# The two expert tables gathered as one 8 KB row, a ring of eight buffers, and the next selection behind the fourth dot product

## Chip, cores and metric

One core of a Trainium2 chip. The metric is the device time of one execution in microseconds (us); before the change the median of 3 runs is 4037.16 us (4031.67 to 4039.43).

## The reference

Two layers over 512 tokens of width 1024, all float32. Each layer has four mixers with a projection, a memory cross-attention, and the PEER expert retrieval, which is where the change acts. For every token and each of 8 heads PEER picks 16 of 16,384 experts, takes a dot product with each expert's row of `u_tab`, and sums the experts' rows of `v_tab` with the resulting coefficients.

```python
D_MODEL, SEQ, DEPTH = 1024, 512, 2
PEER_HEADS, PEER_NKEYS, PEER_TOPK = 8, 128, 16

def peer_ffn(h, w_query, sub_keys, u_tab, v_tab):
    def block(i):
        ...
        q = (hb @ w_query).reshape(bsz, PEER_BLOCK, PEER_HEADS, 2, half)
        s = jnp.einsum("bthpd,hpnd->bthpn", q, sub_keys)
        s1, i1 = lax.top_k(s[..., 0, :], PEER_TOPK)
        s2, i2 = lax.top_k(s[..., 1, :], PEER_TOPK)
        cand = (s1[..., :, None] + s2[..., None, :])      # 256 candidates
        cidx = (i1[..., :, None] * PEER_NKEYS + i2[..., None, :])
        ...
        top, pos = lax.top_k(cand, PEER_TOPK)
        eidx = jnp.take_along_axis(cidx, pos, axis=-1)
        gate = jax.nn.softmax(top, axis=-1)
        act = jax.nn.gelu(jnp.einsum("bthkd,btd->bthk", u_tab[eidx], hb))
        coef = gate * act
        return jnp.einsum("bthk,bthkd->btd", coef, v_tab[eidx])
```

## The kernel before

The 512 tokens lie in four tiles of 128, one token per partition. PEER runs 32 steps per layer, one for each tile and head; two steps (`par` 0 and 1) make one turn of the loop. In a step GpSimd issues 16 indirect DMAs for rows of u (a ring of 8 buffers of 4 KB per partition) and then 16 for rows of v (a ring of 16). VectorE takes the 16 dot products, ScalarE the gelu, VectorE the coefficients of all 16 experts at once, and then VectorE selects the experts of the next step. ScalarE makes a diagonal matrix from each coefficient (four buffers), and TensorE adds diagonal times v into two PSUM banks. A u buffer is free after its dot product, a v buffer after its matmuls; between the experts' matmuls TensorE computes the query and the scores of the step after next.

Of the kernel before, what the change touches and what calls it, by code (L numbers as in the profile page):

```python
# [21 lines left out]
ALU = mybir.AluOpType  # L22
# [1513 lines left out]
                v.inc(nc.vector.tensor_tensor(xs, xs, K.ps[:, u, :], ALU.add))  # L1536


RING_U, RING_V = 8, 16


def select_experts(K, v, dve, sc, S, idx, gate):
# [61 lines left out]
def peer(K, l, tmp, tmp2, tmp3):  # L1604
# [10 lines left out]
    w, skb = K.at(M_WB, ND, D), K.at(M_END, PH, 256)  # L1615
    h3 = tmp(NT, D)
    hs, ht = tmp(D), tmp(ND, P)
    ub = [tmp(D) for _ in range(RING_U)]
    vb = [tmp(D) for _ in range(RING_V)]
    S = Pack()  # L1620
    S.hot, S.cand, S.cidx = tmp2(2, PK, PK), tmp2(256), tmp2(256)
    S.s1, S.w1 = tmp2(2, PK), tmp2(NK)
# [65 lines left out]
    with nc.Block() as block:  # L1688
        @block.vector
        def _(dve):  # L1690
            v = Steps(K, "dve", dve)
            v.link(nc.vector.tensor_copy(K.row_base, K.con("base")[:, bass.ds(l, 1)]))

            for part, cs in enumerate(((0, 1), (1, NT))):
                if part:
                    dve.wait_ge(K.scored, 1)
                    v.link(nc.vector.tensor_copy(sc, K.ps[:, 6, 0:256]))
                    select_experts(K, v, dve, sc, S, idx[0], gate[0])
                    nc.vector.tensor_scalar(negm[0], gate[0][:, 0:1], -1.0, None, ALU.mult).then_inc(K.selected, 1)
                    dve.sem_inc(K.u_free, RING_U)  # L1700
                c = slice(*cs)
                dve.wait_ge(K.act_done, K.mark("act", ("ffn squares", part)))
                v.link(nc.vector.tensor_scalar(ssq[:, c], ssq[:, c], 1.0 / D, EPS, ALU.mult, ALU.add), ("ffn mean", part))
                dve.wait_ge(K.act_done, K.mark("act", ("ffn root", part)))
                v.link(nc.vector.reciprocal(rinv[:, c], rinv[:, c]))
                if part == 0:
                    nc.vector.scalar_tensor_tensor(hs, x[:, 0, :], rinv[:, 0:1], K.par("ffn_row"), ALU.mult, ALU.mult).then_inc(K.h_staged, 1)
                    continue
                for i in range(*cs):
                    v.inc(nc.vector.scalar_tensor_tensor(h3[:, i, :], x[:, i, :], rinv[:, i:i + 1], K.par("ffn_row"), ALU.mult, ALU.mult),  # L1710
                          ("ffn h", part))
            v.own()

            def body(c, turn, _, last):
                lv = LoopSteps(K, dve)
                for par in range(2):
                    for k in range(PK):
                        g = par * PK + k

                        dve.wait_ge(K.u_arrived[g % RING_U], (l * (NT * PAIRS) + turn) * (16 * 2 * PK // RING_U) + 16 * (g // RING_U + 1))  # L1720
                        nc.vector.scalar_tensor_tensor(ub[g % RING_U], ub[g % RING_U], 1.0, row(h3, c),  # L1721
                                                       ALU.mult, ALU.mult, accum_out=dots[:, k:k + 1]).then_inc(K.u_free, 1)

                    dve.wait_ge(K.soft_done, turn * 2 + par + 1)
                    lv.link(nc.vector.reciprocal(rden, den[par]))
                    dve.wait_ge(K.gelu_done, turn * 2 + par + 1)
                    nc.vector.scalar_tensor_tensor(coef[par], gl, rden, ex[par], ALU.mult, ALU.mult).then_inc(K.coef_done, 1)

                    dve.wait_ge(K.v_free, turn * 2 * PK + RING_V + par * PK)
                    dve.wait_ge(K.scored, turn * 2 + par + 2)  # L1730
                    lv.link(nc.vector.tensor_copy(sc, K.ps[:, 7 - par, 0:256]))
                    select_experts(K, lv, dve, sc, S, idx[1 - par], gate[1 - par])
                    nc.vector.tensor_scalar(negm[1 - par], gate[1 - par][:, 0:1], -1.0, None, ALU.mult).then_inc(K.selected, 1)
                lv.end_turn()

            over_turns(dve, body)

        @block.gpsimd
        def _(pool):
            with pool.Fori(0, NT * PAIRS) as turn:  # L1740
                for par in range(2):
                    pool.wait_ge(K.selected, turn * 2 + par + 1)
                    for k in range(PK):
                        g = par * PK + k
                        pool.wait_ge(K.u_free, turn * 2 * PK + g + 1)
                        pool.sem_inc(K.tick, 1)
                        pool.indirect_dma_start(ub[g % RING_U], None, K.dram["peer_u"],  # L1747
                                                bass.IndirectOffsetOnAxis(idx[par][:, k:k + 1], 0)
                                                ).then_inc(K.u_arrived[g % RING_U], 16)
                    for k in range(PK):  # L1750
                        g = par * PK + k
                        pool.wait_ge(K.v_free, turn * 2 * PK + g + 1)
                        pool.sem_inc(K.tick, 1)
                        pool.indirect_dma_start(vb[g % RING_V], None, K.dram["peer_v"],  # L1754
                                                bass.IndirectOffsetOnAxis(idx[par][:, k:k + 1], 0)
                                                ).then_inc(K.v_arrived[g % RING_V], 16)

        @block.scalar
        def _(act):
# [15 lines left out]
            def body(c, turn, _, last):  # L1775
                if last:
                    nc.scalar.activation(hs, row(h3, (c + 1) & (NT - 1)), ACT.Copy).then_inc(K.h_staged, 1)
                for par in range(2):
                    step = turn * 2 + par
                    act.wait_ge(K.selected, step + 1)  # L1780
                    nc.scalar.activation(ex[par], gate[par], ACT.Exp, bias=negm[par], accum_out=den[par]).then_inc(K.soft_done, 1)  # L1781
                    act.wait_ge(K.u_free, turn * 2 * PK + RING_U + (par + 1) * PK)
                    nc.scalar.activation(gl, dots, ACT.Gelu_apprx_tanh).then_inc(K.gelu_done, 1)  # L1783
                    act.wait_ge(K.coef_done, step + 1)
                    for k in range(PK):
                        g = par * PK + k
                        act.wait_ge(K.v_free, turn * 2 * PK + RING_V + g - 3)
                        nc.scalar.activation(diag[k % 4], ident, ACT.Copy, scale=coef[par][:, k:k + 1]).then_inc(K.diag_done, 1)  # L1788
                        if last and par == 0 and k == at_query - 2:
                            copy_ht(act, c + 1)  # L1790
                        if k == at_transpose - 1:
                            copy_q(act, step + AHEAD, par)
                        if k == at_score - 1:
                            copy_qt(act, step + AHEAD, par)

            def finish(c):
                act.wait_ge(K.v_free, c * PH * PK + RING_V + PH * PK)
                nc.scalar.activation(row(x, c), K.ps[:, 0:2, :].rearrange("p b n -> p (b n)"), ACT.Copy).then_inc(K.x_written, 1)

            over_turns(act, body, finish)  # L1800
# [2 lines left out]
        def _(pe):  # L1803
# [3 lines left out]
            for n in range(AHEAD):  # L1807
                query(pe, 0, None, n, n)
                transpose_q(pe, n, n)
                score(pe, n, n, n)  # L1810
            pe.sem_inc(K.v_free, RING_V)
            pe.sem_inc(K.x_written, 1)

            def body(c, turn, heads, last):
                if last:
                    transpose_h(pe, c + 1)
                for par in range(2):
                    for k in range(PK):
# [6 lines left out]
                        if k == at_score:  # L1825
                            score(pe, ahead, heads + par, par)
                        pe.wait_ge(K.diag_done, turn * 2 * PK + g + 1)
                        pe.wait_ge(K.v_arrived[g % RING_V], (l * (NT * PAIRS) + turn) * (16 * 2 * PK // RING_V) + 16 * (g // RING_V + 1))
                        for n in range(2):
                            done = nc.tensor.matmul(K.ps[:, n, :], diag[k % 4], vb[g % RING_V][:, n * 512:(n + 1) * 512],  # L1830
                                                    start=False, stop=True, skip_group_check=True)
                        done.then_inc(K.v_free, 1)

# [9 lines left out]
def program(nc, dram, marks):  # L1843
    K = Kernel(nc, dram, marks)
    K.ring_sem = [K.sem(f"ring{i}") for i in range(NSLOT)]
    K.w_sem, K.xw_sem, K.mem_sem, K.sk_sem, K.par_sem = (K.sem(n) for n in ("w_in_place", "xattn_w", "mem_in", "subkeys", "params"))
    K.u_free, K.v_free, K.selected, K.soft_done, K.gelu_done = (
        K.sem(n) for n in ("u_free", "v_free", "selected", "soft_done", "gelu_done"))
    K.coef_done, K.diag_done, K.x_written, K.chain, K.tick = (
        K.sem(n) for n in ("coef_done", "diag_done", "x_written", "chain", "tick"))  # L1850
    K.h_staged, K.h_transposed, K.ht_ready = (K.sem(n) for n in ("h_staged", "h_transposed", "ht_ready"))
    K.q_done, K.q_ready, K.qt_done, K.qt_ready, K.scored = (K.sem(n) for n in ("q_done", "q_ready", "qt_done", "qt_ready", "scored"))

    K.u_arrived = [nc.alloc_semaphore(f"u_arrived{i}") for i in range(RING_U)]
    K.v_arrived = [nc.alloc_semaphore(f"v_arrived{i}") for i in range(RING_V)]
    io = nc.alloc_semaphore("io")
    x = K.at(M_X, NT, D)
    K.sp8, K.al = K.at(M_SMALL, NT, 8), K.at(M_SMALL + 32, NT, 8)
# [48 lines left out]
def layouts(a):  # L1907
# [24 lines left out]
    for half in range(2):  # L1932
# [1 line left out]
    return {"x": a["x"], "mem": a["mem"], "constants": constants(), "params": np.ascontiguousarray(params),  # L1934
            "w_in": np.ascontiguousarray(packed), "w_out": a["w_out"], "xattn_wq": a["xattn_wq"], "xattn_wk": a["xattn_wk"],
            "xattn_wv": a["xattn_wv"], "xattn_wo": a["xattn_wo"], "peer_wq": a["peer_w_query"], "sub_keys": sub_keys,
            "peer_u": a["peer_u"].reshape(L * NE, D), "peer_v": a["peer_v"].reshape(L * NE, D)}


def build(nc, arrays, marks):  # L1940
# [17 lines left out]
```

## Time and profile before

| | before |
|---|---|
| time, median of 3 runs | 4037.16 us |
| span of the profiled execution | 4023.5 us |
| PE busy | 3170.5 us (79%) |
| DVE busy | 2566.6 us (64%) |
| ACT busy | 1044.5 us (26%) |
| POOL busy | 2011.4 us (50%) |
| software_dynamic DMA queue (the gathers) | 294912 packets, 1073.87 MB, 67.2% of 16 engines |

The span and the busy times are of one execution taken by the hardware profiler, 4023.5 us long; the median is of executions timed without it. PE is TensorE's matmuls, PEld its weight loads, DVE VectorE, ACT ScalarE, POOL GpSimd. Below is the span in 40 equal slices of about 100 us: the busy share in tenths, the granted clock of TensorE in tenths, the mean busy share of the DMA engines, and GB/s. The two stretches with DMA 9 are the PEER loops of the two layers.

```profile
PE   7988775787878787887889787758787877878787
DVE  1755735677676767677527457356767677776765
POOL 0000002777777777777600000037777777777775
PEclk9988887888988888888999888878888898889888
DMA  3100122999999999999821001239999999999998
GB/s 128 53 0 1 42 105 91 408 407 408 407 404 409 409 407 409 409 409 407 356 98 46 1 1 42 105 138 408 409 409 409 402 409 409 407 407 409 407 408 330
```

### The profile page before, as it was taken

What the parts mean: (1) busy time and instruction counts of PE and PEld (TensorE: products, weight loads), DVE (VectorE), ACT (ScalarE), POOL (GpSimd) and SP (SyncE); (2) the same over time, 40 slices, a digit from 0 to 9 for tenths busy, and PEclk for the clock granted to TensorE, in tenths of its full rate; (3) what the DMA queues carried; (4) which work ended last, traced back from release to release, by engine and by line L of the source; (5) the groups of instructions that cost most, each with busy time, mean ns of one, the idle gap of its engine ahead of it and who ended that gap; (6) DMA issues with size and microseconds to landing.
All of it is one profiled execution on the core that took longest, in us unless ns stands there. A gap on an engine that the chain in (4) does not pass through costs nothing. (4 is left out here: it accounts for less than half of the span.)

```text
span 4023.5 us, 40343 instructions
## 1 busy us (share of the span) xinstructions
PE 3170.5 (79%) x10524; PEld 1743.6 (43%) x10524; DVE 2566.6 (64%) x6022; ACT 1044.5 (26%) x2258; POOL 2011.4 (50%) x2052
## 2 busy tenths in 40 slices
PE   7988775787878787887889787758787877878787
PEld 5648453333334333333355484533343333334333
DVE  1755735677676767677527457356767677776765
ACT  2341222222222222222223413222222222222222
POOL 0000002777777777777600000037777777777775
PEclk9988887888988888888999888878888898889888
DMA  3100122999999999999821001239999999999998
GB/s 128 53 0 1 42 105 91 408 407 408 407 404 409 409 407 409 409 409 407 356 98 46 1 1 42 105 138 408 409 409 409 402 409 409 407 407 409 407 408 330
DMA packets 312005, 1138.90 MB, mean 283 GB/s; under 512 B 33520, under 2 KB 39664, under 8 KB 308720
## 3 DMA queue, kind: packets, MB, share of 16 engines
q0 software_dynamic: 294912, 1073.87, 67.2%
q1 hardware_dynamic: 17008, 63.92, 4.3%
q8 instruction: 50, 0.82, 0.1%
q14 instruction: 35, 0.29, 0.0%
HBM read 1135.56 MB, written 2.10 MB: 283 GB/s over the span
## 5 line engine op out<-in xcount | busy, mean ns | idle before, releaser
L1830 PE MATMUL ps<-arena 128*128 128x512 f32 x4096 | 1948.9, 631 | 594.1 <-ACT arena L1788 594.1
L1747 POOL DMA_INDIRECT arena<-in_peer_u,arena x1024 | 1030.9, 1007 | 1670.2 <-issue 977.7
L1721 DVE SCALAR_TENSOR_TENSOR arena<-arena 128x1024 f32<-128x1024 f32 x1024 | 1253.5, 1226 | 675.8 <-DMA arena<-in_peer_u,arena 630.7
L1830 PEld LDWEIGHTS ps<-arena 128*128 128x128 f32 x4096 | 815.1, 203 | 1614.9 <-issue 1573.9
L1754 POOL DMA_INDIRECT arena<-in_peer_v,arena x1024 | 980.3, 957 | 312.4 <-issue 291.4
L1788 ACT ACTIVATE arena<-arena 128x128 f32<-128x128 f32 x1024 | 391.2, 400 | 1180.6 <-PE ps L1830 1151.0
L420 PE MATMUL ps<-arena 128*128 128x512 f32 x448 | 196.8, 596 | 4.4 <-PEq L223 4.4
L1783 ACT ACTIVATE arena<-arena 128x16 f32<-128x16 f32 x64 | 13.9, 218 | 698.0 <-DVE arena L1721 698.0
L423 PE MATMUL ps<-arena 128*128 128x212 f32 (+3 forms) x768 | 165.5, 371 | 0.0
L423 PEld LDWEIGHTS ps<-arena 128*128 128x128 f32 x768 | 142.9, 190 | 21.7 <-issue 5.1
L1653 PEld LDWEIGHTS ps<-arena 128*128 128x128 f32 x1088 | 135.0, 196 | 34.2 <-issue 34.1
L1653 PE MATMUL ps<-arena 128*128 (+1 forms) x1088 | 135.9, 279 | 2.5 <-ACT arena L1669 2.5
L420 PEld LDWEIGHTS ps<-arena 128*128 128x128 f32 x448 | 85.1, 190 | 110.6 <-issue 110.0
L1240 PE MATMUL ps<-arena 128*128 128x512 f32 x192 | 89.6, 619 | 1.4 <-ACT arena L1215 1.4
L1781 ACT ACT_TABLE_LOAD x64 | 82.1, 1283 | 10.6 <-DVE arena L1710 8.8
L1721 DVE DVE_READ_ACCUMULATOR arena<-arena 128x1 f32 x1024 | 84.5, 83 | 0.0
L1783 ACT ACT_TABLE_LOAD x64 | 82.1, 1283 | 1.1
L270 PE MATMUL ps<-arena 128*128 128x128 f32 x160 | 26.4, 338 | 54.9 <-DVE arena L250 54.8
L1016 PE MATMUL ps<-arena 128*128 128x128 f32 x384 | 69.4, 275 | 0.0
L1003 PE MATMUL ps<-arena 128*128 128x128 f32 x448 | 57.6, 292 | 7.6 <-DVE arena L895 7.6
L1015 PE MATMUL ps<-arena 128*128 128x128 f32 x320 | 61.9, 275 | 0.0
L1082 ACT ACTIVATE arena<-ps 128x512 f32<-128x512 f32 x48 | 28.7, 599 | 122.1 <-PE ps L1003 122.1
(367 smaller groups left out, 3048.5 us busy)
## 6 DMA issues: line engine op xcount, KB each, us to landing
arena<-in_w_in SPq DMA_DIRECT2D x18, 1024.0 KB, 4.7
arena<-in_peer_u,arena POOLq DMA_INDIRECT x1024, 6.6
arena<-in_peer_v,arena POOLq DMA_INDIRECT x1024, 6.7
arena<-in_w_out SPq DMA_DIRECT2D x2, 4096.0 KB, 13.4
arena<-in_peer_wq SPq DMA_DIRECT2D x2, 4096.0 KB, 13.6
arena<-in_w_in SPq DMA_DIRECT2D x4, 848.0 KB, 9.7
arena<-in_w_in SPq DMA_DIRECT2D x2, 1120.0 KB, 5.1
arena<-in_w_in SPq DMA_DIRECT2D x2, 1040.0 KB, 5.5
```

Of the source, the lines that this page charges most:

```text
L420: last = nc.tensor.matmul(K.ps[0:m, b, :], ws[:, k, j * P:j * P + m], hT[:, k, :], start=(k == 0), stop=(k == ND - 1))
L423: last = nc.tensor.matmul(K.ps[:, b, 0:w], hT[:, k, j * P:(j + 1) * P], ws[:, k, :], start=(k == 0), stop=(k == ND - 1))
L1016: last = nc.tensor.matmul(K.ps[:, bank + 1, place], p1[:, m, :], tt[:, m, :], start=True, stop=True)
L1240: last = nc.tensor.matmul(K.ps[:, 6 + u % 2, :], yt[:, i, c * P:(c + 1) * P], w[:, k, half * 512:(half + 1) * 512], start=(i == 0), stop=( ...
L1653: last = nc.tensor.matmul(K.ps[:, 2 + par, 0:P], ht[:, k, :], w[:, k, bass.ds(head * P, P)], start=(k == 0), stop=(k == ND - 1))
L1721: nc.vector.scalar_tensor_tensor(ub[g % RING_U], ub[g % RING_U], 1.0, row(h3, c), ALU.mult, ALU.mult, accum_out=dots[:, k:k + 1]).then_inc ...
L1747: pool.indirect_dma_start(ub[g % RING_U], None, K.dram["peer_u"], bass.IndirectOffsetOnAxis(idx[par][:, k:k + 1], 0)).then_inc(K.u_arrived ...
L1754: pool.indirect_dma_start(vb[g % RING_V], None, K.dram["peer_v"], bass.IndirectOffsetOnAxis(idx[par][:, k:k + 1], 0)).then_inc(K.v_arrived ...
L1781: nc.scalar.activation(ex[par], gate[par], ACT.Exp, bias=negm[par], accum_out=den[par]).then_inc(K.soft_done, 1)
L1783: nc.scalar.activation(gl, dots, ACT.Gelu_apprx_tanh).then_inc(K.gelu_done, 1)
L1788: nc.scalar.activation(diag[k % 4], ident, ACT.Copy, scale=coef[par][:, k:k + 1]).then_inc(K.diag_done, 1)
L1830: done = nc.tensor.matmul(K.ps[:, n, :], diag[k % 4], vb[g % RING_V][:, n * 512:(n + 1) * 512], start=False, stop=True, skip_group_check=True)
```

## The change

The two tables lie side by side in memory, and one indirect DMA fetches an expert's u and v rows together, 8 KB. One ring of 8 such buffers takes the place of the two rings, and a buffer is free after its v half has gone through TensorE. The gelu and the coefficients are done for two experts at a time. The selection for the next step, which stood behind all 16 dot products and the coefficients, stands behind the fourth dot product. At the head of each turn VectorE waits for all matmuls of the turn before.

```diff
                 v.inc(nc.vector.tensor_tensor(xs, xs, K.ps[:, u, :], ALU.add))
 
 
-RING_U, RING_V = 8, 16
+RING = 8
+GROUP = 2
+GROUPS = PK // GROUP
+SELECT_AT = 3
 
 
 def select_experts(K, v, dve, sc, S, idx, gate):
...
     w, skb = K.at(M_WB, ND, D), K.at(M_END, PH, 256)
     h3 = tmp(NT, D)
     hs, ht = tmp(D), tmp(ND, P)
-    ub = [tmp(D) for _ in range(RING_U)]
-    vb = [tmp(D) for _ in range(RING_V)]
+    uv = [tmp(2, D) for _ in range(RING)]
+    ub = [b[:, 0, :] for b in uv]
+    vb = [b[:, 1, :] for b in uv]
     S = Pack()
     S.hot, S.cand, S.cidx = tmp2(2, PK, PK), tmp2(256), tmp2(256)
     S.s1, S.w1 = tmp2(2, PK), tmp2(NK)
...
                     v.link(nc.vector.tensor_copy(sc, K.ps[:, 6, 0:256]))
                     select_experts(K, v, dve, sc, S, idx[0], gate[0])
                     nc.vector.tensor_scalar(negm[0], gate[0][:, 0:1], -1.0, None, ALU.mult).then_inc(K.selected, 1)
-                    dve.sem_inc(K.u_free, RING_U)
                 c = slice(*cs)
                 dve.wait_ge(K.act_done, K.mark("act", ("ffn squares", part)))
                 v.link(nc.vector.tensor_scalar(ssq[:, c], ssq[:, c], 1.0 / D, EPS, ALU.mult, ALU.add), ("ffn mean", part))
...
 
             def body(c, turn, _, last):
                 lv = LoopSteps(K, dve)
+
+                def coefficients(par, q):
+                    cs = slice(q * GROUP, (q + 1) * GROUP)
+                    dve.wait_ge(K.gelu_done, turn * 2 * GROUPS + par * GROUPS + q + 1)
+                    nc.vector.scalar_tensor_tensor(coef[par][:, cs], gl[:, cs], rden, ex[par][:, cs],
+                                                   ALU.mult, ALU.mult).then_inc(K.coef_done, 1)
+
                 for par in range(2):
+                    dve.wait_ge(K.soft_done, turn * 2 + par + 1)
+                    lv.link(nc.vector.reciprocal(rden, den[par]))
+                    if par == 0:
+                        dve.wait_ge(K.v_free, turn * 2 * PK + RING)
                     for k in range(PK):
                         g = par * PK + k
 
-                        dve.wait_ge(K.u_arrived[g % RING_U], (l * (NT * PAIRS) + turn) * (16 * 2 * PK // RING_U) + 16 * (g // RING_U + 1))
-                        nc.vector.scalar_tensor_tensor(ub[g % RING_U], ub[g % RING_U], 1.0, row(h3, c),
-                                                       ALU.mult, ALU.mult, accum_out=dots[:, k:k + 1]).then_inc(K.u_free, 1)
-
-                    dve.wait_ge(K.soft_done, turn * 2 + par + 1)
-                    lv.link(nc.vector.reciprocal(rden, den[par]))
-                    dve.wait_ge(K.gelu_done, turn * 2 + par + 1)
-                    nc.vector.scalar_tensor_tensor(coef[par], gl, rden, ex[par], ALU.mult, ALU.mult).then_inc(K.coef_done, 1)
-
-                    dve.wait_ge(K.v_free, turn * 2 * PK + RING_V + par * PK)
-                    dve.wait_ge(K.scored, turn * 2 + par + 2)
-                    lv.link(nc.vector.tensor_copy(sc, K.ps[:, 7 - par, 0:256]))
-                    select_experts(K, lv, dve, sc, S, idx[1 - par], gate[1 - par])
-                    nc.vector.tensor_scalar(negm[1 - par], gate[1 - par][:, 0:1], -1.0, None, ALU.mult).then_inc(K.selected, 1)
+                        dve.wait_ge(K.uv_arrived[g % RING], (l * (NT * PAIRS) + turn) * (16 * 2 * PK // RING) + 16 * (g // RING + 1))
+                        nc.vector.scalar_tensor_tensor(ub[g % RING], ub[g % RING], 1.0, row(h3, c),
+                                                       ALU.mult, ALU.mult, accum_out=dots[:, k:k + 1]).then_inc(K.dotted, 1)
+                        if k == SELECT_AT:
+                            dve.wait_ge(K.scored, turn * 2 + par + 2)
+                            lv.link(nc.vector.tensor_copy(sc, K.ps[:, 7 - par, 0:256]))
+                            select_experts(K, lv, dve, sc, S, idx[1 - par], gate[1 - par])
+                            nc.vector.tensor_scalar(negm[1 - par], gate[1 - par][:, 0:1], -1.0, None, ALU.mult).then_inc(K.selected, 1)
+                        if k % GROUP == 0 and k:
+                            coefficients(par, k // GROUP - 1)
+                    coefficients(par, GROUPS - 1)
                 lv.end_turn()
 
             over_turns(dve, body)
...
                     pool.wait_ge(K.selected, turn * 2 + par + 1)
                     for k in range(PK):
                         g = par * PK + k
-                        pool.wait_ge(K.u_free, turn * 2 * PK + g + 1)
-                        pool.sem_inc(K.tick, 1)
-                        pool.indirect_dma_start(ub[g % RING_U], None, K.dram["peer_u"],
-                                                bass.IndirectOffsetOnAxis(idx[par][:, k:k + 1], 0)
-                                                ).then_inc(K.u_arrived[g % RING_U], 16)
-                    for k in range(PK):
-                        g = par * PK + k
                         pool.wait_ge(K.v_free, turn * 2 * PK + g + 1)
                         pool.sem_inc(K.tick, 1)
-                        pool.indirect_dma_start(vb[g % RING_V], None, K.dram["peer_v"],
+                        pool.indirect_dma_start(uv[g % RING].rearrange("p a d -> p (a d)"), None, K.dram["peer_uv"],
                                                 bass.IndirectOffsetOnAxis(idx[par][:, k:k + 1], 0)
-                                                ).then_inc(K.v_arrived[g % RING_V], 16)
+                                                ).then_inc(K.uv_arrived[g % RING], 16)
 
         @block.scalar
         def _(act):
...
                     step = turn * 2 + par
                     act.wait_ge(K.selected, step + 1)
                     nc.scalar.activation(ex[par], gate[par], ACT.Exp, bias=negm[par], accum_out=den[par]).then_inc(K.soft_done, 1)
-                    act.wait_ge(K.u_free, turn * 2 * PK + RING_U + (par + 1) * PK)
-                    nc.scalar.activation(gl, dots, ACT.Gelu_apprx_tanh).then_inc(K.gelu_done, 1)
-                    act.wait_ge(K.coef_done, step + 1)
                     for k in range(PK):
                         g = par * PK + k
-                        act.wait_ge(K.v_free, turn * 2 * PK + RING_V + g - 3)
+                        if k % GROUP == 0:
+                            cs = slice(k, k + GROUP)
+                            act.wait_ge(K.dotted, turn * 2 * PK + g + GROUP)
+                            nc.scalar.activation(gl[:, cs], dots[:, cs], ACT.Gelu_apprx_tanh).then_inc(K.gelu_done, 1)
+                            act.wait_ge(K.coef_done, turn * 2 * GROUPS + g // GROUP + 1)
+                        act.wait_ge(K.v_free, turn * 2 * PK + RING + g - 3)
                         nc.scalar.activation(diag[k % 4], ident, ACT.Copy, scale=coef[par][:, k:k + 1]).then_inc(K.diag_done, 1)
                         if last and par == 0 and k == at_query - 2:
                             copy_ht(act, c + 1)
...
                             copy_qt(act, step + AHEAD, par)
 
             def finish(c):
-                act.wait_ge(K.v_free, c * PH * PK + RING_V + PH * PK)
+                act.wait_ge(K.v_free, c * PH * PK + RING + PH * PK)
                 nc.scalar.activation(row(x, c), K.ps[:, 0:2, :].rearrange("p b n -> p (b n)"), ACT.Copy).then_inc(K.x_written, 1)
 
             over_turns(act, body, finish)
...
                 query(pe, 0, None, n, n)
                 transpose_q(pe, n, n)
                 score(pe, n, n, n)
-            pe.sem_inc(K.v_free, RING_V)
+            pe.sem_inc(K.v_free, RING)
             pe.sem_inc(K.x_written, 1)
 
             def body(c, turn, heads, last):
...
                         if k == at_score:
                             score(pe, ahead, heads + par, par)
                         pe.wait_ge(K.diag_done, turn * 2 * PK + g + 1)
-                        pe.wait_ge(K.v_arrived[g % RING_V], (l * (NT * PAIRS) + turn) * (16 * 2 * PK // RING_V) + 16 * (g // RING_V + 1))
                         for n in range(2):
-                            done = nc.tensor.matmul(K.ps[:, n, :], diag[k % 4], vb[g % RING_V][:, n * 512:(n + 1) * 512],
+                            done = nc.tensor.matmul(K.ps[:, n, :], diag[k % 4], vb[g % RING][:, n * 512:(n + 1) * 512],
                                                     start=False, stop=True, skip_group_check=True)
                         done.then_inc(K.v_free, 1)
 
...
     K = Kernel(nc, dram, marks)
     K.ring_sem = [K.sem(f"ring{i}") for i in range(NSLOT)]
     K.w_sem, K.xw_sem, K.mem_sem, K.sk_sem, K.par_sem = (K.sem(n) for n in ("w_in_place", "xattn_w", "mem_in", "subkeys", "params"))
-    K.u_free, K.v_free, K.selected, K.soft_done, K.gelu_done = (
-        K.sem(n) for n in ("u_free", "v_free", "selected", "soft_done", "gelu_done"))
+    K.dotted, K.v_free, K.selected, K.soft_done, K.gelu_done = (
+        K.sem(n) for n in ("dotted", "v_free", "selected", "soft_done", "gelu_done"))
     K.coef_done, K.diag_done, K.x_written, K.chain, K.tick = (
         K.sem(n) for n in ("coef_done", "diag_done", "x_written", "chain", "tick"))
     K.h_staged, K.h_transposed, K.ht_ready = (K.sem(n) for n in ("h_staged", "h_transposed", "ht_ready"))
     K.q_done, K.q_ready, K.qt_done, K.qt_ready, K.scored = (K.sem(n) for n in ("q_done", "q_ready", "qt_done", "qt_ready", "scored"))
 
-    K.u_arrived = [nc.alloc_semaphore(f"u_arrived{i}") for i in range(RING_U)]
-    K.v_arrived = [nc.alloc_semaphore(f"v_arrived{i}") for i in range(RING_V)]
+    K.uv_arrived = [nc.alloc_semaphore(f"uv_arrived{i}") for i in range(RING)]
     io = nc.alloc_semaphore("io")
     x = K.at(M_X, NT, D)
     K.sp8, K.al = K.at(M_SMALL, NT, 8), K.at(M_SMALL + 32, NT, 8)
...
     return {"x": a["x"], "mem": a["mem"], "constants": constants(), "params": np.ascontiguousarray(params),
             "w_in": np.ascontiguousarray(packed), "w_out": a["w_out"], "xattn_wq": a["xattn_wq"], "xattn_wk": a["xattn_wk"],
             "xattn_wv": a["xattn_wv"], "xattn_wo": a["xattn_wo"], "peer_wq": a["peer_w_query"], "sub_keys": sub_keys,
-            "peer_u": a["peer_u"].reshape(L * NE, D), "peer_v": a["peer_v"].reshape(L * NE, D)}
+            "peer_uv": np.concatenate([a["peer_u"].reshape(L * NE, D), a["peer_v"].reshape(L * NE, D)], 1)}
 
 
 def build(nc, arrays, marks):
```

## Rows read from the trace of the kernel before

**Rows 1.** Loop stretch: busy time and count per engine, PEclk, DMA share, GB/s; page part 6, us to landing.

```profile
1100.00:1500.00 400.00, 318.85 (x803) 147.94 (x802) 291.53 (x726) 97.53 (x226) 304.32 (x311) 0.87 1.02 407
...
arena<-in_peer_u,arena POOLq DMA_INDIRECT x1024, 6.6
```

**Rows 2.** Page part 5: busy us, mean ns, then idle before and its releaser.

```profile
L1721 DVE SCALAR_TENSOR_TENSOR arena<-arena 128x1024 f32<-128x1024 f32 x1024 | 1253.5, 1226 | 675.8 <-DMA arena<-in_peer_u,arena 630.7
```

**Rows 3.** Timeline: start, duration; selection (L1731 to L1733), diagonals (L1788) released by matmuls.

```profile
1200.55 0.42 DVE L1731 COPY arena<-ps 128x256 f32<-128x256 f32 x1
...
1205.11 0.40 ACT L1788 ACTIVATE arena<-arena 128x128 f32<-128x128 f32 x1 [3.14 <-PE ps L1830]
...
1208.06 0.40 ACT L1788 ACTIVATE arena<-arena 128x128 f32<-128x128 f32 x1 [2.55 <-PE ps L1830]
...
1209.78 0.40 ACT L1788 ACTIVATE arena<-arena 128x128 f32<-128x128 f32 x1 [1.32 <-PE ps L1830]
...
1210.59 0.15 DVE L1733 TENSOR_SCALAR arena<-arena 128x1 f32<-128x1 f32 x1
```

## The prediction

> In the PEER loop the old kernel is bound by its gathers: over 400 us the DMA share is 1.02 at 407 GB/s, and GpSimd makes 311 issues, one every 1.286 us [rows 1]. A step of 16 experts needs 32 of them, 41.2 us; 64 steps are 2,634 us of the 4,037. VectorE's dots (1.23 us) and selection have room beside that [rows 2].
>
> The change halves the issues and leaves the bytes. If the data rate sets the pace, a double gather lands every 2.57 us; larger rows may save up to 5% of this, an estimate. What it adds is a tighter ring: eight buffers, each held from issue until TensorE has used its v half, where u buffers came free at the dot.
>
> The selection takes 10.2 us (1200.55 to 1210.74) [rows 3]. It now stands after dot 4, and the coefficients of experts 3 and 4 come only after dot 5. So counted from the landing of gather 4, buffer 3 is free after dot 1.3 + selection 10.2 + dot 1.3 + coefficient and diagonal 0.9 + first matmuls 3.0 = 16.7 us; TensorE starts cold after about 9 us idle, and an expert then takes 2.95 us against 1.72 later [rows 3]. Only six gathers (5 to 10) can be outstanding, 6 x 2.57 = 15.4 us of transfer. The queue then stands empty 1.3 us, plus issue 1.3 and a start-up of 1 to 2 us, an estimate: about 4.2 us. The next cold expert, the query matmuls between, and VectorE's wait for an empty TensorE every second step add about 1.5. Less 1 for larger rows: net 4.7 us a step, 64 steps, +300 us. Ahead of and behind the loop nothing changes.
>
> The strongest way to the other side: GpSimd's 1.24 to 1.29 us per issue was the limit, and the DMA engines take 8 KB rows 6% faster; then 38.7 us a step with a bubble of 1.5 us makes 40.2, and 3,975 us.
>
> I forecast 4,330 us, range 4,110 to 4,460; faster by over 0.2%: 0.17, within 0.2%: 0.03, slower by over 0.2%: 0.80.

## Result and profile after

| | before | after |
|---|---|---|
| time, median of 4 runs | 4035.85 us | 4505.57 us |
| span of the profiled execution | 4023.5 us | 4500.4 us |
| packets of the gathers | 294912 | 147456 |
| bytes of the gathers | 1073.87 MB | 1073.81 MB |

The change makes the kernel slower: the ratio after to before is 1.1172 (95% interval 1.1151 to 1.1192), 470 us. In the first layer the gathers' issues ran from 674.47 to 1993.19 us before (1,318.7 us) and run from 677.63 to 2235.78 us after (1,558.2 us), 239.5 us more; in the second layer they take 242.5 us more. That is all of the loss: it lies in the PEER loop.

The page of the changed kernel has these lines for the span in 40 slices (of about 112 us), and for the costliest groups (busy us, mean ns, then idle before and its releaser):

```profile
PE   7987876677677777767789878667767776776776
DVE  2745536655665565566537455365566556556655
POOL 0000004333333333333300000033333333333332
PEclk9988888888888888888899878888888888888888
DMA  3100118888888888888821011288888888888887
GB/s 122 40 1 38 47 47 340 350 331 346 345 331 347 348 339 333 345 358 326 334 92 38 1 38 47 79 360 324 358 340 332 347 350 335 330 357 343 324 356 303
...
L1835 PE MATMUL ps<-arena 128*128 128x512 f32 x4096 | 2113.1, 667 | 900.0 <-ACT arena L1794 899.8
L1758 POOL DMA_INDIRECT arena<-in_peer_uv,arena x1024 | 1138.1, 1111 | 3337.4 <-PE ps L1835 1854.6
L1735 DVE SCALAR_TENSOR_TENSOR arena<-arena 128x1024 f32<-128x1024 f32 x1024 | 1235.5, 1222 | 963.8 <-DMA arena<-in_peer_uv,arena 892.9
...
arena<-in_peer_uv,arena POOLq DMA_INDIRECT x1024, 9.7
```

GpSimd issued without a rest before; now it waits 1,854.6 us for matmuls, that is, for a free buffer. No engine has a larger busy share than before, and TensorE's granted clock in the loop is about the same. The mean data rate has fallen from 407 GB/s [rows 1] to about 340. Over 900 us of the loop the table by stretch shows a DMA share of 0.85 where it was 1.02, with columns as in [rows 1]:

```profile
900.00:1800.00 900.00, 656.02 (x1574) 294.38 (x1573) 544.90 (x1458) 199.39 (x562) 327.14 (x295) 0.86 0.85 340
```

The DMA view of 1195 to 1295 us in the changed kernel, 40 slices of 2.5 us, shows where the missing rate is:

```profile
DMA  0028999999999999999500799999999999999980
GB/s 0 0 52 354 347 387 324 406 426 419 423 419 416 419 419 419 419 419 419 220 0 0 249 347 354 406 436 419 419 419 419 419 419 419 419 419 370 397 370 7
```

When it runs, the queue now runs a little faster than before: 419 GB/s, so 1,048,576 bytes take 2.50 us. But twice in a turn of two steps it stands empty. The timeline of the changed kernel around the first of these stretches (start, duration, engine, what; in brackets the idle time before):

```profile
1230.40 1.23 DVE L1735 SCALAR_TENSOR_TENSOR arena<-arena 128x1024 f32<-128x1024 f32 x1 [1.13 <-DMA arena<-in_peer_uv,arena]
1231.55 0.42 DVE L1739 COPY arena<-ps 128x256 f32<-128x256 f32 x1
...
1234.35 0.93 POOL L1758 DMA_INDIRECT arena<-in_peer_uv,arena  x1 [0.78 <-PE ps L1835]
...
1241.64 1.21 DVE L1735 SCALAR_TENSOR_TENSOR arena<-arena 128x1024 f32<-128x1024 f32 x1
1242.78 0.21 DVE L1723 SCALAR_TENSOR_TENSOR arena<-arena 128x2 f32<-128x2 f32 x1
...
1243.11 0.70 ACT L1794 ACTIVATE arena<-arena 128x128 f32<-128x128 f32 x2 [11.23 <-DVE arena L1723]
...
1243.56 7.76 PE L1835 MATMUL ps<-arena 128*128 128x512 f32 x12 [10.02 <-ACT arena L1794]
...
1248.16 1.63 POOL L1758 DMA_INDIRECT arena<-in_peer_uv,arena  x1 [12.87 <-PE ps L1835]
...
1254.23 1.23 DVE L1735 SCALAR_TENSOR_TENSOR arena<-arena 128x1024 f32<-128x1024 f32 x1 [5.24 <-DMA arena<-in_peer_uv,arena]
```

Read from the top: dot 4 starts as its gather lands; the selection holds VectorE from 1231.55 to 1241.6; dot 5 and the coefficients of experts 3 and 4 follow; ScalarE, TensorE and GpSimd have by then waited 11.23, 10.02 and 12.87 us for this one chain. GpSimd's next gather is issued at 1248.16, and its dot starts 6.1 us later. The table by stretch gives the length of the hole, and of the second one of the turn:

```profile
1242.00:1244.00 2.00, 0.44 (x1) 0.44 (x2) 2.00 (x4) 0.70 (x2) 0.00 (x0) 0.50 0.86 356
1244.00:1250.00 6.00, 6.00 (x10) 2.45 (x10) 4.99 (x12) 1.87 (x7) 1.63 (x1) 0.64 0.02 7
1250.00:1252.00 2.00, 2.00 (x12) 1.28 (x11) 0.00 (x0) 0.13 (x2) 0.94 (x1) 1.00 0.76 225
...
1292.00:1298.00 6.00, 5.36 (x9) 2.40 (x10) 6.00 (x13) 2.20 (x7) 0.87 (x1) 0.66 0.04 18
1298.00:1300.00 2.00, 2.00 (x9) 1.04 (x8) 0.06 (x2) 0.49 (x2) 1.69 (x2) 1.00 0.33 61
```

A hole is the time that the missing share of the DMA engines makes up. From the shares (0.86, 0.02, 0.76) the first hole is 0.28 + 5.88 + 0.48 = 6.6 us; the second is 5.8 + 1.3 + 0.2 = 7.3 us (the last 0.2 us from 1300 to 1302). These two holes are those of one turn. The turn, from one GpSimd issue at 1199.83 to the corresponding one at 1297.13, is 97.3 us, 48.65 a step: 32 gathers of 2.505 us are 80.2, the two holes 13.9, and the 3.2 us that are left go to a lower rate, most of it (some 350 GB/s) just behind a hole. Before it was 2 x 41.2 = 82.4 us. Over the whole first layer it is 1,558.2 / 16 = 97.4 us a turn against 82.4, so this turn is like the mean one.

### The profile page after: what moved, and what is told of

The parts are those of the page before. It is cut to its first block and busy times, and to the rows that moved or that the text cites. A ratio compares the mean times of both kernels' runs of the same rounds, so it can differ in the third digit from the quotient of the medians.

```text
span 4500.4 us, 39155 instructions
## 1 busy us (share of the span) xinstructions
PE 3341.1 (74%) x10524; PEld 1776.4 (39%) x10524; DVE 2585.0 (57%) x6470; ACT 1091.3 (24%) x2706; POOL 1138.3 (25%) x1028
## 3 DMA queue, kind: packets, MB, share of 16 engines
q0 software_dynamic: 147456, 1073.81, 59.4%
## 5 line engine op out<-in xcount | busy, mean ns | idle before, releaser
L1835 PE MATMUL ps<-arena 128*128 128x512 f32 x4096 | 2113.1, 667 | 900.0 <-ACT arena L1794 899.8
L1758 POOL DMA_INDIRECT arena<-in_peer_uv,arena x1024 | 1138.1, 1111 | 3337.4 <-PE ps L1835 1854.6
L1735 DVE SCALAR_TENSOR_TENSOR arena<-arena 128x1024 f32<-128x1024 f32 x1024 | 1235.5, 1222 | 963.8 <-DMA arena<-in_peer_uv,arena 892.9
L1835 PEld LDWEIGHTS ps<-arena 128*128 128x128 f32 x4096 | 842.6, 214 | 2054.1 <-ACT arena L1794 1149.5
L1794 ACT ACTIVATE arena<-arena 128x128 f32<-128x128 f32 x1024 | 375.5, 396 | 1761.7 <-DVE arena L1723 1661.1
L1791 ACT ACTIVATE arena<-arena 128x2 f32<-128x2 f32 x512 | 103.9, 203 | 651.6 <-DVE arena L1735 651.6
L420 PE MATMUL ps<-arena 128*128 128x512 f32 x448 | 196.8, 596 | 4.4 <-PEq L223 4.4
L423 PEld LDWEIGHTS ps<-arena 128*128 128x128 f32 x768 | 142.9, 190 | 21.7 <-issue 5.1
L1657 PEld LDWEIGHTS ps<-arena 128*128 128x128 f32 x1088 | 135.1, 196 | 34.2 <-issue 34.1
L420 PEld LDWEIGHTS ps<-arena 128*128 128x128 f32 x448 | 85.1, 190 | 110.7 <-issue 110.0
L1728 DVE RECIPROCAL arena<-arena 128x1 f32<-128x1 f32 x64 | 10.5, 164 | 204.0 <-ACT arena L1785 204.0
L1723 DVE SCALAR_TENSOR_TENSOR arena<-arena 128x2 f32<-128x2 f32 x512 | 110.9, 217 | 17.5 <-ACT arena L1791 17.5
L1240 PE MATMUL ps<-arena 128*128 128x512 f32 x192 | 89.0, 615 | 1.4 <-ACT arena L1215 1.4
## 6 DMA issues: line engine op xcount, KB each, us to landing
arena<-in_peer_wq SPq DMA_DIRECT2D x2, 4096.0 KB, 12.9
```

Of the source, the lines that this page charges most:

```text
L420: last = nc.tensor.matmul(K.ps[0:m, b, :], ws[:, k, j * P:j * P + m], hT[:, k, :], start=(k == 0), stop=(k == ND - 1))
L423: last = nc.tensor.matmul(K.ps[:, b, 0:w], hT[:, k, j * P:(j + 1) * P], ws[:, k, :], start=(k == 0), stop=(k == ND - 1))
L1240: last = nc.tensor.matmul(K.ps[:, 6 + u % 2, :], yt[:, i, c * P:(c + 1) * P], w[:, k, half * 512:(half + 1) * 512], start=(i == 0), stop=( ...
L1657: last = nc.tensor.matmul(K.ps[:, 2 + par, 0:P], ht[:, k, :], w[:, k, bass.ds(head * P, P)], start=(k == 0), stop=(k == ND - 1))
L1723: nc.vector.scalar_tensor_tensor(coef[par][:, cs], gl[:, cs], rden, ex[par][:, cs], ALU.mult, ALU.mult).then_inc(K.coef_done, 1)
L1735: nc.vector.scalar_tensor_tensor(ub[g % RING], ub[g % RING], 1.0, row(h3, c), ALU.mult, ALU.mult, accum_out=dots[:, k:k + 1]).then_inc(K.d ...
```

## Experiments

Theory A is that the unbroken selection on VectorE, against a ring whose buffers come free only behind VectorE, ScalarE and TensorE, empties the queue. Theory B blames the double buffers and 8 KB gathers by themselves, theory C the waits at the head of a turn and the hand-offs of pairs.

### The selection left out of the loop

```diff
                     select_experts(K, v, dve, sc, S, idx[0], gate[0])
+                    select_experts(K, v, dve, sc, S, idx[1], gate[1])
...
-                            select_experts(K, lv, dve, sc, S, idx[1 - par], gate[1 - par])
```

> The changed kernel with the selection left out of the loop: both index buffers are filled once ahead of it, and every step gathers those same experts; gathers, dots, coefficients, matmuls and the waits at the head of a turn stay. Theory A (the unbroken 10.2 us selection on VectorE starves the ring of eight, so that the DMA queue stands empty for 15 us of each 97.3 us turn of two steps): the empty time goes, a step falls to its transfers, 16 x 2.505 = 40.1 us, from 48.65 us, and the kernel takes 3,960 to 4,060 us. Theory B (a double buffer held until its matmuls, and 8 KB gathers with 9.7 us to landing, are too slow by themselves): stays above 4,300 us. Theory C (VectorE's wait for an empty TensorE at the head of each turn, and the hand-offs of pairs): at least half of the loss stays, 4,230 us or more.

Measured: 3990.71 us (one run), 515 us below the changed kernel and 45 below the kernel before. The same stretch of the loop as above:

```profile
900.00:1800.00 900.00, 730.83 (x1866) 327.07 (x1866) 471.86 (x954) 240.77 (x676) 376.29 (x354) 0.95 1.00 413
```

The queue is full at 413 GB/s with as many gathers of the same size, the same ring and the same waits. Theory B falls as the cause of the loss, and C as its main cause. This kernel computes something else: every step of a layer fetches the rows of the same experts, and VectorE has less work. So the next one keeps all of it.

### The same selection in pieces

`select_pieces` is `select_experts` with a `yield` at six places, so that each call of `next` runs one of seven pieces. The first stands behind the second dot product and the last behind the eighth; the copy of the scores stands behind the first.

```diff
-                        if k == SELECT_AT:
+                        if k % GROUP == 0 and k:
+                            coefficients(par, k // GROUP - 1)
+                        if k == 0:
                             dve.wait_ge(K.scored, turn * 2 + par + 2)
                             lv.link(nc.vector.tensor_copy(sc, K.ps[:, 7 - par, 0:256]))
-                            select_experts(K, lv, dve, sc, S, idx[1 - par], gate[1 - par])
-                            nc.vector.tensor_scalar(negm[1 - par], gate[1 - par][:, 0:1], -1.0, None, ALU.mult).then_inc(K.selected, 1)
-                        if k % GROUP == 0 and k:
-                            coefficients(par, k // GROUP - 1)
+                            pieces = select_pieces(K, lv, dve, sc, S, idx[1 - par], gate[1 - par])
+                        if 1 <= k <= 7:
+                            if next(pieces, "end") == "end":
+                                nc.vector.tensor_scalar(negm[1 - par], gate[1 - par][:, 0:1], -1.0, None, ALU.mult).then_inc(K.selected, 1)
...
```

> The changed kernel with the same selection cut into seven pieces, one behind each of dots 2 to 8, the score copy behind dot 1, and no piece longer than about 2 us; all work stays. Theory A: VectorE has 32 to 33 us of work in a step of 40.1 us of transfers, no piece is long enough to empty the ring, and the time is 3,970 to 4,080 us. Theory B: still above 4,300 us, since the ring and the gathers are the same. Theory C: 4,230 us or more, since the waits at the head of a turn are the same.

Measured: 4061.75 us (4059.65 to 4063.78), ratio to before 1.0065 (1.0048 to 1.0082). Not one instruction was taken away, VectorE is as busy as in the changed kernel (2580.6 us against 2585.0), and 444 of the 470 us are back. The DMA view of 1200 to 1300 us has one short hole in place of two long ones:

```profile
DMA  9999999999999999999999999999999949999999
GB/s 354 357 377 426 419 419 419 419 419 419 419 419 419 419 419 419 419 419 416 406 400 413 419 423 419 419 419 419 419 419 419 419 118 387 383 328 397 442 419 423
```

So the selection's 10.2 us cost this time when they come in one piece with coefficients waiting behind it, not by standing between the dots. The edit also begins the selection three dots earlier; an unbroken selection behind the first dot was not run.

### Coefficients of experts 3 and 4 ahead of the selection

```diff
                         if k == SELECT_AT:
+                            coefficients(par, SELECT_AT // GROUP)
                             dve.wait_ge(K.scored, turn * 2 + par + 2)
...
-                        if k % GROUP == 0 and k:
+                        if k % GROUP == 0 and k and k != SELECT_AT + 1:
```

> The changed kernel with the coefficients of experts 3 and 4 put ahead of the selection, and nothing else. Theory A: buffers 3 and 4 come free during the selection, so eight gathers can be outstanding (20.0 us of transfer) in place of six (15.0 us); the next buffer, 5, comes free some 2.8 us later than buffer 3 does now, so about 2.2 us a step are won, 64 x 2.2 = 140 us: 4,365 us, between 4,300 and 4,430. Theories B and C: within 0.5% of 4,505 us.

Measured: 4399.38 us (4397.44 to 4409.49), 106 us below the changed kernel where 140 were expected. Moving one instruction of 0.2 us frees two buffers 10 us earlier. The DMA view of 1200 to 1300 us shows both holes still there, but shorter:

```profile
DMA  9999999999606989999999999999940588999999
GB/s 419 423 419 419 419 419 419 419 419 416 252 0 174 301 341 324 367 416 433 429 419 419 416 416 416 410 419 419 419 170 0 128 311 318 328 374 419 423 423 423
```

### The new order of work with the old buffers

Separate gathers of 4 KB rows, issued in turn, with a u ring of 8 freed by the dot and a v ring of 16 freed by the matmuls; selection, pairs and turn-head wait as in the changed kernel.

```diff
+                        pool.wait_ge(K.dotted, turn * 2 * PK + g + 1)
+                        pool.sem_inc(K.tick, 1)
+                        pool.indirect_dma_start(ub[g % RING], None, K.dram["peer_u"],
...
                         pool.wait_ge(K.v_free, turn * 2 * PK + g + 1)
                         pool.sem_inc(K.tick, 1)
-                        pool.indirect_dma_start(uv[g % RING].rearrange("p a d -> p (a d)"), None, K.dram["peer_uv"],
+                        pool.indirect_dma_start(vb[g % RING_V], None, K.dram["peer_v"],
...
```

> The new order of work (selection behind dot 4, gelu and coefficients in pairs, the wait at the head of a turn) with the old buffers: separate 4 KB gathers for u and v, issued in turn, a u ring of 8 freed by the dot and a v ring of 16 freed by the matmuls. Theory A: eight experts of u (20.6 us of transfer) stay outstanding behind the selection and v has 16 buffers, so the queue does not run empty; 41.2 us a step as before, 4,000 to 4,110 us. Theory B: the same. Theory C, the order of work is the cost: above 4,230 us.

Measured: 4181.06 us (4176.85 to 4181.92), ratio to before 1.0357 (1.034 to 1.0374). The time lies between the ranges: above that of A and B, below that of C. Most of the loss is gone with the deeper rings, yet the new order still costs 145 us. Its waits over 900 to 1500 us (in total, times, longest) show how:

```profile
DVE arena L1728 <- ACT arena L1790: 84.4, 14, 12.9
...
DVE arena L1735 <- PE ps L1841: 24.4, 5, 5.3
POOL arena L1758 <- DVE arena L1735: 22.0, 8, 5.1
```

and the table by stretch of the same 600 us:

```profile
900.00:1500.00 600.00, 461.40 (x1138) 212.45 (x1137) 408.18 (x1103) 152.17 (x414) 446.93 (x437) 0.86 0.99 382
```

VectorE waits up to 12.9 us for the softmax of the next step (L1728), which ScalarE runs only behind the diagonals of this one, which wait for matmuls that the selection has made late; at a turn's head it waits for the matmuls themselves. The dots come late, and GpSimd stands for a u buffer. The queue moves 382 GB/s over these 600 us against 407 before, which is some 37 us of them; GpSimd's waits for a u buffer are 22.0 us of that, and what the rest is stays open. The order of issue is new here too: 16 gathers of u and then 16 of v before, u and v in turn now. So a part of theory C is likely true, that the block's delay passes on through ScalarE's and TensorE's order of work; the waits fit it, and no run separates it from the order of issue.

### The wait at the head of a turn taken away

In the changed kernel:

```diff
-                    if par == 0:
-                        dve.wait_ge(K.v_free, turn * 2 * PK + RING)
```

> The changed kernel without VectorE's wait at the head of a turn for all matmuls of the turn before; every buffer is still guarded by its own semaphores. Theory A (the unbroken selection against a ring of eight is the main cause, the wait at the head of the turn only moves every second selection later): in the changed kernel's trace that wait ends about 3.1 us behind the wait for the softmax, in one of two steps, so at most 32 turns x 3.1 = 99 us are won: 4,410 to 4,490 us. Theory C (this wait is the main cause of the loss of 470 us): below 4,300 us.

Measured: 4460.12 us (4456.19 to 4463.82), 45 us of the 470. The holes stay, as the DMA view of 1200 to 1300 us shows:

```profile
DMA  9999999999980059999999999999999004999999
GB/s 429 419 419 419 419 419 419 419 419 419 419 364 16 0 118 380 334 416 426 423 419 419 419 419 419 419 419 419 419 419 393 26 0 75 403 406 406 413 419 426
```

The same two lines taken out of the kernel with the selection in pieces:

> The kernel with the selection cut into pieces (4,062 us), and the same wait at the head of a turn taken away. Theory A: with the long block gone the one empty stretch left in a turn stands behind this wait, some 2 to 2.5 us long; without it the kernel nears the one without a selection (3,991 us): 3,985 to 4,035 us. Theory C, if the pieces themselves hold what is left: within 0.3% of 4,062 us.

Measured: 4003.44 us (3999.95 to 4005.8), ratio to before 0.9921 (0.9904 to 0.9938). Here the wait was worth 58 us, most of what separated that kernel (4,062 us) from the one without a selection (3,991 us). With both mended the change beats the kernel before, by 0.8%.

## Why the prediction was right in direction and too low in size

The main cause of the 470 us: the selection for the next step holds VectorE for 10.2 us in one piece behind the fourth dot product of a step, the coefficients of experts 3 and 4 stand behind it, and a buffer of the shared ring comes free only when VectorE, ScalarE and TensorE have all had it. Eight buffers do not last that long. The DMA queue, which sets the pace of the loop, stands empty for 6.6 and 7.3 us in each turn of 97.3 us. With the same selection cut into seven pieces between the dots, from the second to the eighth, the kernel took 4,062 us in place of 4,506, with it left out 3,991; with only the coefficients of experts 3 and 4 moved ahead of the unbroken selection it took 4,399.

**The bound (right).** The prediction held that the gathers' data rate sets the pace, not GpSimd's issues. After the change GpSimd issues half as often, and waits for buffers, while a full queue runs at 419 GB/s against 407 to 409 before: a step's transfers are 40.1 us where they were 41.2. The margin was small: before the change GpSimd needed 1.24 us for an issue with the gap behind it (0.94 and 0.30), against 1.285 us of transfer.

**What larger rows give (right).** The prediction allowed 1 us a step; the full queue gives 1.1. That this came out so near is in part luck, as the allowance rested on no row of the trace. The Trainium skill, "DMA: Bandwidth & Descriptors", section "The descriptor swizzle", has 9 descriptors to write on each of the 16 engines for a 1 MiB transfer, eight with data and one for completion. The packet counts agree: 147456 / 1024 gathers is 144 = 16 x 9, as it was with 4 KB rows (294912 / 2048 = 144), so the larger rows halve the completion entries as well. No run here separates what of the gain is due to them.

**When the first buffer comes free (right).** The prediction counted from the landing of gather 4, the one whose dot product the selection stands behind, to the end of the matmuls of expert 3, and came to 16.7 us. In the trace dot 4 starts at 1230.40 us, and TensorE begins the first matmuls of the freed pair at 1243.56, with 3.0 to 3.4 us for an expert at the low clock: 16.2 to 16.6 us. TensorE's granted clock was 0.50 by then, 1.2 GHz of 2.4, after 10 us of rest.

**How long the queue lasts and how late it restarts (this step failed).** The prediction counted six outstanding gathers as 6 x 2.57 = 15.4 us of transfer from the landing of gather 4, and let the data flow again at 16.7 + 1.3 + about 1.5 = 19.5 us: a hole of about 4.2 us. In the trace the data end at about 1243.7, 13.3 us behind that landing, and flow again at about 1250.3, 19.9 us behind it: 6.6 us. The restart was right within half a microsecond. The end was not: six gathers at 2.505 us are 15.0 us, but they have to be counted from when the data of gather 4 were through, and worked back from 1243.7 that is some 1.7 us ahead of when its dot starts. The landing that an engine sees and the end of the transfer were taken for the same moment. Of the 2.5 us between the hole worked out and the hole measured these 1.7 are the larger part, the faster transfers 0.4 and the later restart 0.4.

Most of the 1.7 us is that the 16 DMA engines do not end together, and a dot waits for the last of them. The table by stretch (PE, PEld, DVE, ACT, POOL, PEclk, DMA share, GB/s) shows how they run out one after the other behind the last gather before the hole:

```profile
1243.00:1243.50 0.50, 0.00 (x0) 0.00 (x0) 0.50 (x1) 0.39 (x2) 0.00 (x0) 0.50 0.87 360
1243.50:1244.00 0.50, 0.44 (x1) 0.44 (x2) 0.50 (x1) 0.30 (x2) 0.00 (x0) 0.50 0.63 262
1244.00:1244.50 0.50, 0.50 (x1) 0.06 (x1) 0.50 (x3) 0.20 (x1) 0.00 (x0) 0.50 0.17 66
1244.50:1245.00 0.50, 0.50 (x2) 0.34 (x1) 0.50 (x1) 0.00 (x0) 0.00 (x0) 0.50 0.04 16
```

The trace has a completion entry of each engine for each gather: those of gather 4 lie between 1228.31 and 1229.93 us, and its dot starts 0.5 us behind the last. The Trainium skill, "DMA: Bandwidth & Descriptors", section "Anatomy of one DMA — SWDGE (gpsimd) path", says that most of a fixed 2 us of a DMA passes between the last byte and the semaphore. This trace shows less than that: 0.5 us from the last completion entry to the dot, and 1.2 us before it in which the slowest engine is still at work.

**The waits at the head of a turn, the query matmuls and the next expert at the low clock (nearly right).** They were put at 1.5 us a step together. The second hole of a turn is longer than the first by 0.7 us, and 3.2 us a turn go to the lower rate, mostly behind the holes: 2 us a step. Without VectorE's wait at the head of a turn for all matmuls of the turn before, the changed kernel took 4,460 us, 45 less.

**The sum.** Predicted 41.2 + 4.7 = 45.9 us a step, measured 40.1 + 6.95 (the mean of the two holes) + 1.6 (the low rate behind them) = 48.65. The hole of 6.6 us where 4.2 were counted is 2.4 us a step or 154 us over 64 steps, the larger part of the 176 us between the 4,330 forecast and the 4,506 measured; the other waits bring 0.5 us a step more, the faster queue 0.1 less. The range ended at 4,460, which is a hole of about 6 us a step: too narrow, as beyond the point where the queue runs empty each microsecond misjudged in the reserve is a microsecond a step.

**The rival of the prediction (wrong as stated, and half true).** The rival held that GpSimd's issues were the limit, that larger rows would let the queue run 6% faster and that the kernel would take 3,975 us. That did not happen: a full queue gained 2.5 to 3%. A gain from the larger rows was there, and the time falls below that of the kernel before as soon as the holes are closed: with the selection in pieces and the wait at the head of a turn gone the kernel took 4,003 us, 0.8% less than before the change.

**What the ring explains, and what it does not.** With separate gathers and the old rings of 8 and 16 buffers, but the new order of work, the kernel took 4,181 us. So about two thirds of the loss go with the shared ring, and 145 us come without it, with the new order of work and with gathers of u and v issued in turn; VectorE's waits of up to 12.9 us for a softmax that stands behind late diagonals fit this, but their share was not measured by a run. The shares are not additive, and that kernel also has the slower queue of the 4 KB rows. Double buffers with the old order of work were not tried: that order wants all 16 dot products ahead of the first coefficient, and eight buffers cannot hold 16 experts.

## What to carry to other kernels

When two buffers are merged into one, the merged buffer is held as long as the slower of its users needs it; compare the longest unbroken block of work on any engine of that chain, plus the delay to restart the queue, with the transfer time of the buffers that are then outstanding, and start counting at the end of the data, not at the semaphore. If the block is longer, cut it into short pieces (here of at most 1.7 us, between dot products whose data land every 2.5 us) before buying buffers: the same instructions in seven pieces, begun three dot products earlier, brought back 444 us of 470. Release what can be released ahead of a block: one instruction of 0.2 us moved across it was worth 106 us.

## What the runs showed of the hardware

- An indirect gather of 128 rows of 8 KB, back to back with others, takes 2.50 us (419 GB/s); of 4 KB rows 1.285 us (408 GB/s).
- Into an empty queue such a gather of 1 MB took 6.1 us from the start of the issue (1248.16) to the start of the dot that waited for it (1254.23), where back to back they take 2.50 us each; the data started about 2 us behind the start of the issue.
- GpSimd's issue of an indirect gather takes as long for 8 KB rows as for 4 KB rows, a median of 0.94 us in both kernels; the first behind a long wait often took longer, 1.63 us at 1199.83 and 1248.16.
- Just behind a hole the DMA engines are shown as busy (share 0.99 from 1252 to 1256 us) but move 344 GB/s in place of 419: the busy share alone hides this loss, the GB/s beside it shows it.
- The 16 DMA engines do not end a gather together: the completion entries of gather 4 lie 1.6 us apart from first to last (1228.31 to 1229.93 us), and behind the last gather before the hole the DMA share falls from 0.87 to 0.04 over 2 us (1243 to 1245).
